# Moving the last h tile's final arithmetic from the first to the second down-projection unit

### What does this kernel compute?

```python
def swiglu(x, wg, wu, wd):
    return (jax.nn.silu(x @ wg) * (x @ wu)) @ wd          # h = silu(x wg) * (x wu), then the down projection
...
def trunk_layer(x, p, conv_hist, gla_s0, lw):
    x = x + 0.5 * swiglu(rms_norm(x, n_f1), wg1, wu1, wd1)   # D_MODEL 1024, D_FF 2816, 1024 tokens
```

### What was edited?

The six VectorE instructions that finish the last pair's h (two multiplications and four sums in hq) leave the first down unit and are issued at the start of VectorE's program for the second. The store of hq and the reloads of x wait on their last sum, as before; SyncE's program is unchanged, and so is every instruction.

```diff
--- before.py
+++ after.py
@@ -1470,8 +1470,6 @@
                 w_sum(u + 1, 4)
 
             def down_after_change(u):
-                k = PAIRS - 1
-                first = u == UP_UNITS
                 add_product(u, 0)
                 w_op_lo(u, 2)
                 h_part_lo(u, 3)
@@ -1485,14 +1483,8 @@
                 w_op_lo(u, 6)
                 h_part_lo(u, 6)
                 add_product(u, 4)
-                if first:
-                    h_product(u - 1, k, 2, 5, 2)
-                    h_product(u - 1, k, 3, 3, 1)
                 w_op_lo(u + 1, 0)
                 w_op_lo(u + 1, 1)
-                if first:
-                    h_sums(k)
-                    h_last_sum(u - 1, k)
                 add_product(u, 5)
                 w_sum(u + 1, 1)
                 w_sum(u + 1, 2)
@@ -1508,7 +1500,16 @@
                 add_product(u + 1, 2)
                 w_op_lo(u + 1, 6)
 
+            def last_h():
+                u, k = UP_UNITS - 1, PAIRS - 1
+                h_product(u, k, 2, 5, 2)
+                h_product(u, k, 3, 3, 1)
+                h_sums(k)
+                h_last_sum(u, k)
+
             def down_second(u):
+                if u == UP_UNITS + 1:
+                    last_h()
                 add_product(u, 3)
                 w_op_lo(u + 1, 0)
                 w_op_lo(u + 1, 1)
```

### What did one profiled run look like?

How to read it: one execution, slowest core, us unless ns; L and a number is a source line. 1 busy time by engine, 2 the same in 40 slices (tenths; PEclk the granted TensorE clock), 3 DMA queues, 4 the chain that set the end, 5 groups by cost and what they waited for, 6 DMA issues and landing times. The chain is left out here.

```text
span 977.5 us, 13114 instructions; the slowest of 8 cores (972.3 to 977.5 us)
## 1 busy us (share of the span) xinstructions
PE 952.5 (97%) x4998; PEld 811.5 (83%) x4998; DVE 746.4 (76%) x1102; ACT 447.9 (46%) x650; POOL 3.7 (0%) x19
## 2 busy tenths in 40 slices
PE   7999999999999999999999999999999999999997
PEld 6778888888888888887788788777788988999997
DVE  3888776777677677769768777889741997999885
ACT  4844333334334343355226224346422466666665
POOL 0000000000000000000000000000000000000000
PEclk8999999999999999999999999999899999999999
DMA  7304326314314213258519217314220649987880
GB/s 200 145 1 162 119 71 220 119 43 162 119 44 151 108 66 119 109 170 271 204 51 322 86 48 215 109 39 164 86 65 22 175 150 209 309 275 271 278 285 32
DMA packets 39070, 141.52 MB, mean 145 GB/s; under 512 B 4896, under 2 KB 6880, under 8 KB 33504
## 3 DMA queue, kind: packets, MB, share of 16 engines
q1 hardware_dynamic: 38864, 140.66, 43.9%
q10 hardware_dynamic: 144, 0.03, 0.0%
HBM read 119.64 MB, written 21.03 MB: 144 GB/s over the span
## 5 line engine op out<-in xcount | busy, mean ns | idle before, releaser
L2113 PE MATMUL ps<-op_hi,wr_hi 128*128 128x512 f32 x840 | 329.6, 392 | 7.9 <-DVE wr_lo L1295 4.0
L2113 PE MATMUL ps<-op_lo,wr_hi 128*128 128x512 f32 x840 | 327.7, 390 | 0.0
L2113 PE MATMUL ps<-op_hi,wr_lo 128*128 128x512 f32 x840 | 327.4, 390 | 0.0
L2113 PEld LDWEIGHTS ps<-op_hi,wr_hi 128*128 128x128 f32 x840 | 158.0, 188 | 47.7 <-DVE x L1451 9.8
L2113 PEld LDWEIGHTS ps<-op_hi,wr_lo 128*128 128x128 f32 x840 | 158.1, 188 | 33.1
L2113 PEld LDWEIGHTS ps<-op_lo,wr_hi 128*128 128x128 f32 x840 | 158.1, 188 | 32.4
L840 ACT ACTIVATE wr_hi<-wr_raw 128x512 fp32r<-128x512 f32 (+1 forms) x124 | 75.9, 617 | 168.5 <-DVE wr_raw L1304 68.2
L1295 DVE TENSOR_TENSOR wr_lo<-wr_raw,wr_hi 128x512 fp32r<-128x512 f32 (+1 forms) x124 | 80.9, 670 | 8.5 <-ACT wr_hi L840 4.0
L1451 DVE SCALAR_TENSOR_TENSOR x<-ps,x 128x512 f32<-128x512 f32 x84 | 57.3, 686 | 37.6 <-PE ps L2113 37.5
L2203 PE MATMUL ps<-xhl,wh 128*128 128x268 f32 (+2 forms) x336 | 82.8, 338 | 1.0 <-DVE wl L1545 0.8
L1545 DVE TENSOR_TENSOR wl<-wst,wh 128x1024 fp32r<-128x1024 f32 (+1 forms) x64 | 75.5, 1197 | 9.4 <-ACT wh L934 9.3
(11 more groups left out here) (288 smaller groups left out, 1396.9 us busy)
## 6 DMA issues: line engine op xcount, KB each, us to landing
wst<-w_units SPq DMA_DIRECT2D x100, 512.0 KB, 5.2
h_ops<-hq SPq DMA_DIRECT2D x11, 1792.0 KB, 6.6
op_raw<-h_ops SPq DMA_DIRECT2D x14, 1024.0 KB, 8.7
wpair<-w_up SPq DMA_DIRECT2D x11, 1024.0 KB, 4.9
wpair<-w_gate SPq DMA_DIRECT2D x10, 1024.0 KB, 9.4
wpair<-w_down SPq DMA_DIRECT2D x8, 1024.0 KB, 6.1
op_raw<-h_ops SPq DMA_DIRECT2D x7, 768.0 KB, 6.2
x<-x_slots SPq DMA_DIRECT2D x5, 1024.0 KB, 9.3
```

The costliest lines, as they stand in the source:

```text
L2113: last = pe.matmul(out, w_[idx][:, m, :], x_[:, n, :], start=idx in (0, 1, 3) and m == 0 and w_ is wr_hi and x_ is xh_, stop=m == npair - ...
```

### How long did it take before?

| quantity | before |
|---|---|
| median of 3 runs | 979.9 us (979.42 to 980.82) |
| profiled execution | 979.23 us, span of its slowest core 977.5 us |
| PE (TensorE matmul) busy | 952.5 us, 97% of the span |
| DVE (VectorE) busy | 746.4 us, 76% |
| ACT (ScalarE) busy | 447.9 us, 46% |
| granted TensorE clock, mean of the core | 0.990 |

### Did it help?

Change in run time: +0.52%.

The kernel after takes 985.26 us (median of 6 runs, 984.85 to 987.34) against 980.1 us before (6 runs): ratio 1.0052, 95% interval 1.0036 to 1.0068, so 5.1 us slower. Its profiled execution took 985.45 us, with spans of 973.2 to 983.7 us on the eight cores, where the kernel before had 972.3 to 977.5 us. Some cores did not lose anything that shows in their span, which starts at a core's own first instruction; the time is set by those that did.

The account below looks back on a forecast made before the run. The prediction took PE to bound the kernel, except where VectorE hands it weights late. A late start of 1.3 us plus 1.6 us of slow clock, about 2.9, less some hedge, gave 2.5 us slower: 982.4 us, between 979.2 and 985.2.

Parts of the forecast that it names:

- the side: Direction of the whole kernel's time: slower, by 2.5 us, with chances of 0.57 slower, 0.31 within 0.2% and 0.12 faster.
- PE's first wait: Second down unit, PE idle 2.31 us for the third product's weights: their low part comes at 471.9 instead of 473.3, saving 1.5 us.
- The slow clock after that wait: Second down unit: PE ran about three microseconds at granted clock 0.59; perhaps 1.6 us of that is saved too.
- h would be finished at 480.0: Second down unit: the six instructions start after the third product's addition, about 475.5, so h is done at 480.0, before at 467.5.
- short waits: Second down unit: late additions cost PE most of the saving; the third unit's first product ends near 490.4, before at 491.8.
- The weights would land near 498: Fourth down unit's weights: the reload is issued at 487.1 and the weights behind it land near 498, before about 485.5.
- PE would wait 3 us: Third down unit: the third addition comes at 501.2, so the fifth product, before at 499.9, waits 3 us.
- the mechanism: Third down unit: VectorE's low part of the late fourth-unit weights stands ahead of the second addition, so PE's fifth product waits.
- The sum of 2.5 us: Whole kernel: 1.3 us plus 1.6 us of slow clock at the third unit's wait, about 2.9, less some hedge, 2.5 us slower.
- The other side: Fourth unit's weights land by 495, no wait arises, the saved wait and clock stay: 977.6 us; chance of faster 0.12.

### Why was the prediction right about the side and short on the size?

The main cause of the 5.1 us is the fourth down unit's weights landing late. SyncE issues them behind the last pair's store and the two reloads of x, so when h is finished 12.7 us later, they leave 7.9 us later than before (487.3 instead of 479.4), and only 0.9 us behind the reloads instead of 4.8. VectorE has its additions behind them, and PE stands still 1.7 to 5.6 us at the fifth of the third down unit's seven products. With those weights alone issued ahead of the store, the kernel took 0.9991 of the time before (0.9979 to 1.0004) instead of 1.0052. With the arithmetic left in the first unit and only the store made late, it took 1.0056 (1.0040 to 1.0071). The one takes the whole loss away, the other makes it.

- **Taking six instructions of 3.7 us off VectorE would shorten PE's first wait, ahead of the second down unit's third product, by only 1.5 us: right.** It was 2.31 to 2.36 us long and is 0.76 us on all eight cores. What bounds it now is that the second unit's first product has to be finished before VectorE can add it; VectorE now idles there for 2.0 us.
- **The slow clock after that wait, 1.6 us, might come back too: right.** After the short wait the granted clock stayed at 1.00. Before, it fell on seven cores and not on the eighth. From VectorE's addition of the first unit's fourth product to its last addition of all down units, the seven took 211.3 us and the eighth 209.7 us; this stretch is what "from addition to addition" means below.
- **h would be finished at 480.0, and the second unit would lose most of the saving in short waits: right.** On core 6 the store left at 480.29, and the waits were 0.41 and 0.97 us. PE began the third unit 1.2 us earlier than before, counted from the first unit's fourth addition; 1.4 us had been forecast. With the weights issued early this gain is what stays: 210.1 us on four cores against 211.3. It is the clock's gain. On the one core whose clock had not fallen before, PE had begun the third unit 0.4 us earlier than it does now on any core: from the second unit's third product to there PE now takes 2.0 us longer at the same clock, and the shorter first wait gives back only 1.6.
- **The weights would land near 498, and PE would wait 3 us: the mechanism was right; the landing held on four cores and was mis-sized on the other four.** Cores count from their own starts; from the first unit's fourth addition on, 498 is 39.5 us on the core that was read. After the change the weights were in use 38.6 to 39.6 us after that addition on four cores, and 41.3 to 43.1 us on the other four, with waits of 1.7 to 2.7 and of 3.9 to 5.6 us. The estimate added two gaps read on one core of the trace before, and neither was typical. From the store to the reloads it took 7.05 us; in that trace the other seven cores had 5.7 to 6.2, and after the change it was 5.7 to 6.1. From the reloads' issue to the landing it took 10.9 us, the time for which the DMA engines had looked busy; in that trace the weights landed 11.9 us after that issue on the core that was read, the earliest of the eight, and 14.4 us on the latest. After the change they were in use 11.3 to 12.1 us after it on four cores and 13.9 to 15.4 us on the others. The first error hid a part of the second, so it was in part luck that 498 came out right for half of the cores. A wait of 3 us was also rounded up: the prediction's own times make 2.7.
- **Left out of the estimate: a load that is new at that time.** With the change the fifth unit's weights are issued while the awaited ones are still under way. On core 6 the DMA engines had moved 4.13 MB from the reloads' issue until the awaited weights were in use, on core 7 3.53 MB; the reloads and these weights alone are 3.15 MB. Holding the fifth unit's weights back brought the latest of the eight from 15.4 to 13.4 us, and the time to 1.0046 (1.0034 to 1.0059), not clearly lower.
- **The sum of 2.5 us: short by half, from the late landing on four cores.** The sum was 1.3 us by which the fifth product starts late and 1.6 us at the slow clock, less a hedge of 0.4. On core 6 the fifth product started 46.3 us after the first unit's fourth addition, instead of 41.1 before, so 5.1 us late, and the slow clock cost 1.5 us (from this product's start to the next one's it took 4.25 us instead of 2.72). Together 6.6 us; from addition to addition the core lost 6.7 us (218.0 against 211.3). The four cores with the late landing lost 5.2 to 6.7 us, the other four 0.8 to 2.8 us against those 211.3; so the sum fits the cores with the early landing, and the time is set by the others. The measured ratio makes 985.0 us of the 979.9 that the prediction started from, at the very end of its range of 979.2 to 985.2.
- **The other side, that the weights land by 495 and no wait arises: it came true on no core.** Counted from the first unit's fourth addition 495 is 36.5 us, and the earliest weights were in use after 38.6 us; even there PE waited 1.7 us. Its time of 977.6 us was too low as well, and no sum of the prediction gives it: without any wait at the fifth product, with the weights issued early, the ratio was 0.9991, which makes 979.0 us.

The rate at which a core was served is part of the late landing. These are busy times, clock, DMA share and GB/s by stretch after the change, first for core 6, whose weights came 14.5 us after their issue, and then for core 7, whose weights came after 10.5 us:

```profile
488.00:492.00 4.00, 4.00 (x19) 3.31 (x18) 2.53 (x5) 1.15 (x2) 0.00 (x0) 1.00 0.86 256
492.00:496.00 4.00, 3.68 (x17) 2.72 (x16) 0.69 (x1) 0.00 (x0) 0.00 (x0) 1.00 1.02 274
...
488.00:492.00 4.00, 4.00 (x20) 3.30 (x19) 0.97 (x2) 0.00 (x0) 0.00 (x0) 1.00 1.00 403
492.00:496.00 4.00, 4.00 (x19) 3.34 (x18) 0.25 (x1) 0.92 (x2) 0.00 (x0) 1.00 1.02 299
```

With the DMA engines shown as busy throughout in three of the four stretches, core 7 got 403 and then 299 GB/s, core 6 256 and then 274. Why is open: each core's times count from its own first instruction, so these stretches of two cores cannot be laid over each other. The Trainium skill, "HBM Reference", section "Specifications (TRN2)", says that the two cores of a pair share about 716 GB/s of memory bandwidth, and that a core streaming alone gets about 425 GB/s. Core 7's 403 lies under what a core alone gets by that; the 256 to 299 lie even under half of what a pair shares, so an even split between two cores would not explain them, and no run here shows which core slowed which. A late start is another part: on core 6 the DMA engines were idle for 2.1 us after the reloads' issue, on core 7 for 0.9. It was 1.8 to 2.1 us on all four cores with the late landing and 0.9 to 1.0 us on the other four; why is open too.

### What carries over to other kernels?

An instruction that is moved to a quieter place of its own engine takes along everything that waits for its result, and in an in-order queue also whatever is issued behind that: here the price was paid by weights that have nothing to do with h. Before moving a store, list what is issued behind it and by when each landing is needed; a load that needs nothing of the store can be put ahead of it, as the run with the weights first shows. When the metric is the slowest of several cores, size a transfer by the worst core's landing, not by the one core that the page shows: in the trace before, that core's landing was the earliest of the eight.

### What did the runs show of the hardware that was not expected?

The length of PE's idle time alone did not decide whether the granted clock fell. These are stretches after the wait at the third unit's fifth product, for core 1, which had waited 2.71 us, and then core 2, which had waited 2.40 us:

```profile
502.00:506.00 4.00, 4.00 (x19) 3.28 (x19) 2.84 (x5) 1.86 (x3) 0.00 (x0) 1.00 0.00 0
...
502.00:506.00 4.00, 3.66 (x10) 2.94 (x11) 2.87 (x5) 1.26 (x2) 0.00 (x0) 0.58 0.00 2
```

In the same 4 us core 1 has 19 matmuls and core 2, whose wait ended 0.34 us into them, has 10. In the kernel before, after idle times of 2.31 to 2.36 us, seven cores fell to about half speed for a few microseconds and one stayed at 1.00; with the store alone made late, the same idle times left two of the eight at 1.00. The slow pace shows in single matmuls too: on core 6 they follow each other every 0.43 us after the wait of 5.56 us, and every 0.23 us three microseconds later, the two levels being 1.2 and 2.4 GHz. After 0.76 us of idle time all eight cores stayed at 1.00.
